# Rows of k and v for the retention heads: block transposes on VectorE and DMAs inside SBUF instead of transposes on TensorE

## The chip, the core and the metric

One NeuronCore of a Trainium2 chip runs the kernel. The metric is the device time of one execution in microseconds, the median over several runs. TensorE is called PE, VectorE DVE, ScalarE ACT, GpSimd POOL and SyncE SP, as in the profile; PEq, ACTq and SPq are the sequencers that issue an engine's instructions. The on-chip memories are SBUF (operands, 128 partitions) and PSUM (PE's results, eight banks).

## The reference, cut to what matters

Two layers run on 336 tokens: 16 learned meta tokens, 256 prompt tokens and 8 sample sequences of 8 tokens. The first layer is multi-scale retention with 8 heads, the second a gated short convolution.

```
proj = h @ w_in                                   # q, k (256 a head), v, g (512 a head)
q, k = rotary(q, pos) * dk**-0.5, rotary(k, pos)
scores = einsum('bhld,bhmd->bhlm', q, k) * dmask
out = einsum('bhlm,bhmv->bhlv', scores, v) + (q @ S) * q_decay
S_new = S * s_decay + einsum('bhmd,bhmv->bhdv', k * k_decay, v)
y = (silu(g) * group_norm(out)) @ w_out
x = layer_norm(alpha * x + y)
```

All arithmetic is float32 grade. Where the kernel multiplies on PE it splits an operand into a rounded part and a rest (names ending in `hi` and `lo`) and adds three products.

## The kernel before, in words

The retention layer runs head by head. A head has 32 **chunks**, numbered 0 to 31: chunk i is one 512 KB block of weights. Chunks 0 to 3 make q, 4 to 7 make k, 8 to 15 make the four 128-column blocks of v (two chunks each), 16 to 23 those of the gate, 24 to 31 are the output projection. The work on a chunk is a chain over four engines:

- SP loads it into one of four slots of `w_raw` (`load_chunk`, L319). It waits for `w_l`, that is until the rest of the chunk four places earlier has been made.
- ACT rounds it into one of two slots of `w_hi` (`round_chunk`, L530).
- DVE makes the rest, `w_lo = w_raw - w_hi` (`rest_chunk`, L781).
- PE multiplies (`proj`): 16 matmuls with `w_hi` (L1262, L1263), then a wait for `w_lo`, then 8 matmuls with `w_lo` (L1267).

Every engine runs its own program in the order in which it is written. On PE, ACT and DVE the function `side(i)` holds whatever else a head needs, and it stands behind chunk i: on DVE the order is `rest_chunk(i)`, `side(i)`, `rest_chunk(i+1)`; on ACT `round_chunk(i)`, `side(i)`, `round_chunk(i+1)`, except that for the i listed in `EARLY` the rounding of chunk i+1 goes ahead of `side(i)`. SP's program (`head_loads`) has the 32 loads of a head in order and, among them, small copies within SBUF (`stack_rows`, L338 and L340, for i of 17 to 25) and loads of states (L362). A wait in any of these programs holds all that follows on that engine.

PE leaves k and v with features in partitions and tokens along the free dimension. The state update needs k with tokens in partitions (**rows of k**: three groups of 128, 128 and 80 tokens, list `KEY`), and the products of scores and v need v in the same form. How the kernel before gets them:

- k: DVE multiplies the rotated k by the decay of each token (`side(9)`, L907) into `k_dec`. PE transposes it behind chunk 10: 6 transposes (L1323, recorded as L1253 with `qk_raw_or_gate`) into the banks `side3` and `side4`. ACT's `side(12)` rounds the three groups from PSUM into `k_hi` (L593), DVE's `side(12)` makes `k_lo` (L915).
- v: ACT copies each finished block from PSUM into `v_t` (`side(10)`, 12, 14, 16, L585). PE transposes them behind chunk 16: 12 transposes (L1343, recorded as L1253 with `v_t_or_y_norm`). ACT's `side(17)` copies two groups to `v_rows` (L606) and rounds all three into `v_hi` (L607); DVE's `side(17)` makes `v_lo` (L938).

PE's `side(18)` waits for `v_lo` (`vn_l`), forms the products of scores and v, and multiplies q with the states (L1385). The tile names of the trace are those given in `rb(...)` and `sb(...)`; two uses of one buffer share a name, so `qk_raw_or_gate` is also k and `k_dec`.

Of the kernel before, what the change touches and what calls it, by code (L numbers as in the profile page):

```python
# [56 lines left out]
TAB = KD_AT + T  # L57
# [4 lines left out]
SCALE_AT = (15, 16, 21, 22)  # L62
# [28 lines left out]
EARLY = (4, 9)  # L91
# [32 lines left out]
def hybrid_step(nc, x_t, w_head, w_conv, w_cout, s_in, tables, trig, consts, lnp, cw, cs_in,  # L124
                y_t, s_prompt, s_out, cs_out):
    ctx = ExitStack()
    with ctx:
# [41 lines left out]
        raws = rb("qk_raw_or_gate", [2 * DKB * T])  # L169
        vt_yn = rb("v_t_or_y_norm", [3 * DV])  # L170
# [3 lines left out]
        vq, aq = rb("v_rows", [2, DV]), rb("a_last_queries", [2, 32])  # L174

        y_f = rb("y_fold", [2, DV], F32R)
# [13 lines left out]
        k_raw = raws[:, 0:DKB * T].rearrange("p (d n) -> p d n", d=DKB)  # L190
        k_dec = raws[:, DKB * T:2 * DKB * T].rearrange("p (d n) -> p d n", d=DKB)
        gate = raws[:, 0:DVB * N].rearrange("p (d n) -> p d n", d=DVB)
        v_t = vt_yn[:, 0:DVB * T].rearrange("p (d n) -> p d n", d=DVB)
# [37 lines left out]
        p_act = count("proj_read_act", 8)  # L231
        p_dve = count("proj_read_dve", 20, 2)
        tab_in = count("tab_in")
        q_t, q_rot, q_h, q_l = count("q_temp"), count("q_rotated", 2), count("q_hi_made"), count("q_lo_made")
        qz_set, aq_set, vq_set = count("q_spread_set"), count("a_last_set", 2), count("v_rows_set", 2)
        k_t, k_rot, k_h, k_l = count("k_temp"), count("k_rotated", 2), count("k_hi_made"), count("k_lo_made")
        k_d = count("k_decayed", 1)
        sd_set = count("state_decay_set")
        sc_done, a_f, a_h, a_l = count("scores_done", 3), count("a_masked", 3), count("a_hi_made", 3), count("a_lo_made", 3)
        kt_done, kn_h, kn_l = count("k_turned", 3), count("k_rows_hi", 3), count("k_rows_lo", 3)  # L240
        ks_in, vs_in = count("k_stack_in", 8 * 16), count("v_stack_in", 8 * 16)
        kp_in, vp_in = count("k_stack_prompt_in", 4 * 16), count("v_stack_prompt_in", 4 * 16)
        vt_done, vn_h, vn_l = count("v_turned", 3), count("v_rows_hi", 3), count("v_rows_lo", 3)
# [36 lines left out]
        def sums_read(n, k):  # L280

            return (p_dve.sem, p_dve.at(HEADS - 1, 5 + k)) if n == 0 else (o_read.sem, k + 1)
# [26 lines left out]
        def w(src, slot):  # L309
            return src[:, slot, :].rearrange("p (k n) -> p k n", k=8)  # L310


        @block.sync
        def _(sp):
# [27 lines left out]
            def head_loads(h, first):  # L342
                for i in range(first, CPH):
                    load_chunk(0, h, CPH, i, w_head[h, i])
                    if i == 17:
                        sp.wait_ge(kn_l.sem, kn_l.at(h, 3))
# [36 lines left out]
        def _(pool):  # L383
# [5 lines left out]
            pool.memzero(aq[:, :, :])  # L389
            pool.memzero(k_ps[:, :].bitcast(F32))  # L390
# [70 lines left out]
            def head(h, first, last):  # L461
# [5 lines left out]
                if not last:  # L467

                    pool.wait_ge(a_f.sem, a_f.at(h, 3))
                    pool.sem_inc(passed.sem, 1)  # L470
                    pool.dma_start(tab[:, :], tables[h + 1, :, 0:TAB]).then_inc(tab_in.sem, 16)
# [49 lines left out]
        def _(act):  # L521
# [39 lines left out]
            def head(h, first, last=False):  # L561
# [7 lines left out]
                def side(i):  # L569
# [11 lines left out]
                    if 10 <= i <= 16 and i % 2 == 0:  # L581

                        g = 4 + (i - 10) // 2
                        act.wait_ge(w_lu.sem, w_lu.at(h, 2 * g + 2))
                        act.copy(v_t[:, g - 4, :], bank_p[g % 2][:, 0:T]).then_inc(p_act.sem, 1)  # L585
                    if i == 12:
                        for m in range(3):


                            rows = KEY[m][1]  # L590
                            src = (bank_r[3][0:rows, 256 * m:256 * m + 256] if m < 2 else bank_r[4][0:rows, 0:256])
                            act.wait_ge(kt_done.sem, kt_done.at(h, m + 1))
                            act.copy(k_hi[0:rows, m, :], src).then_inc(kn_h.sem, 1)  # L593
# [179 lines left out]
        def _(dve):  # L773
# [13 lines left out]
            dve.memset(y_f[:, 0, :].bitcast(F32), 0.0).then_inc(warm_set.sem, 1)  # L787
            for c in range(XC):
# [54 lines left out]
            def head(h, first, last=False):  # L843
# [29 lines left out]
                def side(i):  # L873
# [30 lines left out]
                    if i == 9:  # L904
                        dve.wait_ge(k_rot.sem, k_rot.at(h, 2))
                        dec = tab[:, KD_AT:KD_AT + T].unsqueeze(1).to_broadcast([P, DKB, T])
                        TT(k_dec, k_raw, dec, ALU.mult).then_inc(k_d.sem, 1)  # L907
                    if i == 12:
                        for m in range(3):
                            rows = KEY[m][1]  # L910
                            src = (bank_r[3][0:rows, 256 * m:256 * m + 256] if m < 2 else bank_r[4][0:rows, 0:256])

                            dve.wait_ge(kn_h.sem, kn_h.at(h, max(m + 1, 2)))
                            o, hi = k_lo[0:rows, m, :], f(k_hi[0:rows, m, :])
                            TT(o, src, hi, ALU.subtract).then_inc(kn_l.sem, 1)  # L915
# [46 lines left out]
                    if i in (23, 24):  # L962
                        for j in range(3) if i == 23 else (3,):

                            dve.wait_ge(yt_done.sem, yt_done.at(h, j + 1))
                            dve.wait_ge(p_act.sem, p_act.at(h, 5 + j))
# [274 lines left out]
        def _(pe):  # L1241
# [30 lines left out]
            pe.wait_ge(warm_set.sem, 1)  # L1272
            zeros = y_f[:, 0, :]
# [22 lines left out]
            def head(h, first, last=False):  # L1296
# [11 lines left out]
                def side(i):  # L1308
# [6 lines left out]
                    if i == 10:  # L1315

                        pe.wait_ge(k_d.sem, k_d.at(h))

                        pe.wait_ge(s_new.sem, s_new.at(h, 0))
                        for m, (t0, rows) in enumerate(KEY):  # L1320
                            bank, c0 = (bank_r[3], 256 * m) if m < 2 else (bank_r[4], 0)
                            for d in range(DKB):
                                x = turn(bank[0:rows, c0 + P * d:c0 + P * d + P], k_dec[:, d, t0:t0 + rows])  # L1323
                            x.then_inc(kt_done.sem, 1)
                    if i in (11, 13):
                        pe.wait_ge(q_l.sem, q_l.at(h))
                        pe.wait_ge(k_l.sem, k_l.at(h))
                        for m in ((0, 1), (2,))[(i - 11) // 2]:
# [9 lines left out]
                    if i == 16:  # L1338
                        pe.wait_ge(p_act.sem, p_act.at(h, 4))
                        pe.wait_ge(a_f.sem, a_f.at(h, 3))  # L1340
                        for m, (t0, rows) in enumerate(KEY):
                            for d in range(DVB):
                                x = turn(bank_r[m][0:rows, P * d:P * d + P], v_t[:, d, t0:t0 + rows])  # L1343
                            x.then_inc(vt_done.sem, 1)
                    if i == 18:

                        pe.wait_ge(vn_l.sem, vn_l.at(h, 3))
                        pe.wait_ge(a_l.sem, a_l.at(h, 3))
                        for t in range(2):
# [8 lines left out]
                    if i in (22, 23):  # L1358
# [4 lines left out]
                        else:  # L1363
                            pe.wait_ge(kn_l.sem, kn_l.at(h, 3))
# [6 lines left out]
                    if i == QS_CHUNK:  # L1371
# [15 lines left out]
                        pe.wait_ge(aq_set.sem, aq_set.at(h, 2))  # L1387
                        pe.wait_ge(vq_set.sem, vq_set.at(h, 2))
                        for m in range(2):
                            x = mm(bank_q[group[m], :], aq[:, m, :], vq[:, m, :], start=False, stop=True)  # L1390
# [16 lines left out]
                def out(i):  # L1407
# [4 lines left out]
                    def hi_rows(e):  # L1412
                        g = 12 + 2 * c + e
                        o = out_bank(c, e)[:, 0:N]
                        if g < 14:
                            pe.wait_ge(p_act.sem, p_act.at(h, g - 5))
                        elif c != 1 or e != 0:
                            pe.wait_ge(p_dve.sem, p_dve.at(h, g - 9))
# [287 lines left out]
```

## Time and profile before

| | |
|---|---|
| time, median of 3 runs | 1681.11 us (1680.73 to 1683.24) |
| span of the profiled execution, first to last instruction | 1679.0 us |
| PE, matmul | 1660.5 us busy, 99% |
| PE, weight load | 1598.1 us, 95% |
| DVE | 1028.6 us, 61% |
| ACT | 607.6 us, 36% |
| POOL | 170.8 us, 10% |
| moved by DMA | 325.25 MB, mean 194 GB/s |

The profiled execution's own time is known as its span, 1679.0 us, 2.1 us under the median of the runs; what lies around the span is not recorded separately. The time of an engine is what its instructions took together; matmuls overlap in the pipeline, so the sum of their durations is longer than the time between their starts.

### The profile page before, as it was taken

Reading aid. Unit: us, or ns where it says so; the run is one execution under the profiler, and the core shown is the slowest. Engines: PE = TensorE matmul, PEld = TensorE weight load, DVE = VectorE, ACT = ScalarE, POOL = GpSimd, SP = SyncE. Lnnn points to the kernel's source line nnn. Section 1 sums busy time; section 2 is a strip of 40 time slices with the busy share of each in tenths; the row PEclk is TensorE's granted clock in tenths of the full one; section 3 lists DMA queues with packets and bytes.
Section 4 is the critical chain, followed back from the end, with each engine's and each line's share of the span. In section 5 each row is a group of like instructions: output and inputs, shape, how many; then the busy total and the mean of one; then the engine's idle time right before and its main releaser. Section 6 shows DMA issues by size and latency. Waiting matters only on the chain.

```text
span 1679.0 us, 30207 instructions
## 1 busy us (share of the span) xinstructions
PE 1660.5 (99%) x11024; PEld 1598.1 (95%) x11024; DVE 1028.6 (61%) x1581; ACT 607.6 (36%) x863; POOL 170.8 (10%) x240
## 2 busy tenths in 40 slices
PE   9999999999999999999999999999999999999996
PEld 9989989989989999998998998999999999999995
DVE  5456556646646636655655664877766666666465
ACT  4333332333333333333333233543333434333333
POOL 1001100100100100100110110420100000000343
PEclk9999999999999999999999999999999999999998
DMA  8447737745854864864774774445754444444442
GB/s 340 152 147 263 265 127 258 281 142 199 302 168 163 283 214 157 288 238 148 263 264 126 260 280 132 138 142 166 256 168 147 142 147 153 138 151 141 150 149 100
DMA packets 97047, 325.25 MB, mean 194 GB/s; under 512 B 13168, under 2 KB 17904, under 8 KB 96960
## 3 DMA queue, kind: packets, MB, share of 16 engines
q1 hardware_dynamic: 76608, 248.71, 44.3%
q0 software_dynamic: 20352, 75.24, 13.2%
q8 instruction: 70, 1.15, 0.3%
q14 instruction: 17, 0.14, 0.0%
HBM read 275.53 MB, written 40.52 MB: 188 GB/s over the span
## 4 chain that ended last, share of the span: by engine, by line
PE 98%; ACT 1%; DVE 0%; DMA 0%; POOL 0%; issue 0%; SPq 0%; ACTq 0%; DVEq 0%; POOLq 0%
PE proj L1262 25%; PE proj L1267 25%; PE proj L1263 25%; PE proj L1422 4%; PE proj L1430 4%; PE proj L1423 4%; PE qs L1385 2%; PE side L1253 1%; PE side L1288 1%; PE side L1246 1%; PE side L1248 1%; PE side L1247 1%; PE qs L1246 0%; PE qs L1247 0%; PE qs L1248 0%; ACT residual L661 0%
## 5 line engine op out<-in xcount | busy, mean ns | idle before, releaser
L1262 PE MATMUL proj<-x_hi,w_hi 128*128 128x322 f32 (+2 forms) x2512 | 766.7, 316 | 0.1
L1263 PE MATMUL proj<-x_lo,w_hi 128*128 128x322 f32 (+2 forms) x2512 | 759.1, 313 | 0.0
L781 DVE TENSOR_TENSOR w_lo<-w_raw,w_hi 128x1024 fp32r<-128x1024 f32 x416 | 513.4, 1237 | 153.8 <-ACT w_hi L530 111.9
L530 ACT CAST w_hi<-w_raw 128x1024 fp32r<-128x1024 f32 x416 | 435.9, 1050 | 454.1 <-PE proj L1263 265.1
L1262 PEld LDWEIGHTS proj<-x_hi,w_hi 128*128 128x128 f32 x2512 | 473.8, 189 | 13.7 <-issue 11.1
L1263 PEld LDWEIGHTS proj<-x_lo,w_hi 128*128 128x128 f32 x2512 | 473.4, 188 | 0.4
L1267 PE MATMUL proj<-x_hi,w_lo 128*128 128x322 f32 (+2 forms) x2512 | 428.8, 313 | 0.3 <-DVE w_lo L781 0.3
L1267 PEld LDWEIGHTS proj<-x_hi,w_lo 128*128 128x128 f32 x2512 | 389.7, 189 | 0.5 <-DVE w_lo L781 0.5
L1422 PE MATMUL proj<-qk_or_z,w_hi 128*128 128x322 f32 x480 | 146.4, 316 | 0.2
L1423 PE MATMUL proj<-qk_or_z,w_hi 128*128 128x322 f32 x480 | 144.0, 311 | 0.0
L810 DVE SCALAR_TENSOR_TENSOR state_update<-state_update,state_decay_of_head,side 128x512 f32<-128x512 f32 x128 | 95.2, 744 | 14.4 <-PE side L1288 11.8
L1422 PEld LDWEIGHTS proj<-qk_or_z,w_hi 128*128 128x128 f32 x480 | 90.5, 189 | 5.6 <-issue 4.1
L871 DVE TENSOR_TENSOR residual<-residual,proj 128x322 f32<-128x322 f32 x120 | 58.6, 488 | 57.4 <-PE proj L1430 55.7
L1423 PEld LDWEIGHTS proj<-qk_or_z,w_hi 128*128 128x128 f32 x480 | 90.6, 189 | 0.5
L1430 PE MATMUL proj<-qk_or_z,w_lo 128*128 128x322 f32 x480 | 89.6, 311 | 0.0
L404 POOL DMA_DIRECT2D s_out<-state_update x64 | 34.1, 533 | 436.6 <-DVE state_update L810 418.0
L1262 PE MATMUL proj<-m_hi,w_hi 128*128 128x320 f32 x256 | 76.1, 311 | 0.0
L1430 PEld LDWEIGHTS proj<-qk_or_z,w_lo 128*128 128x128 f32 x480 | 75.9, 189 | 0.0
L1263 PE MATMUL proj<-m_lo,w_hi 128*128 128x320 f32 x256 | 75.6, 309 | 0.0
L1056 DVE SCALAR_TENSOR_TENSOR ln_centred<-ln_first_sum_or_mean,gain_and_bias,proj 128x320 f32<-128x320 f32 (+1 forms) x46 | 25.2, 549 | 69.0 <-ACT gain_and_bias L671 69.0
L671 ACT COPY gain_and_bias<-proj 128x2 f32<-128x2 f32 x62 | 9.9, 160 | 141.7 <-PE proj L1267 141.4
L585 ACT COPY v_t_or_y_norm<-proj 128x336 f32<-128x336 f32 x32 | 14.1, 439 | 116.8 <-PE proj L1267 116.8
(207 smaller groups left out, 1303.4 us busy)
## 6 DMA issues: line engine op xcount, KB each, us to landing
w_raw<-w_head SPq DMA_DIRECT2D x256, 512.0 KB, 4.2
w_raw<-w_conv SPq DMA_DIRECT2D x128, 512.0 KB, 3.5
state_update<-s_in POOLq DMA_DIRECT2D x64, 512.0 KB, 7.3
s_out<-state_update POOLq DMA_DIRECT2D x64, 512.0 KB, 5.0
te_for_q_or_prompt_state<-s_in SPq DMA_DIRECT2D x32, 512.0 KB, 9.2
w_raw<-w_cout SPq DMA_DIRECT2D x32, 512.0 KB, 3.5
s_prompt<-te_for_q_or_prompt_state POOLq DMA_DIRECT2D x8, 512.0 KB, 3.6
head_table<-tables POOLq DMA_DIRECT2D x8, 441.0 KB, 5.2
```

Source lines behind the costliest of these rows:

```text
L404: pool.dma_start(s_out[b, h - back], sb_[:, b % 4, :, :]).then_inc(sb_out[b % 4].sem, 16)
L530: act.copy(w_hi[:, i % SPL, :], w_raw[:, i % RAW, :]).then_inc(w_h.sem, 1)
L781: TT(w_lo[:, i % SPL, :], w_raw[:, i % RAW, :], f(w_hi[:, i % SPL, :]), ALU.subtract).then_inc(w_l.sem, 1)
L810: dve.scalar_tensor_tensor(s, s, sd_h[:, :], bank_r[1 + r][:, :], ALU.mult, add).then_inc(s_new.sem, 1)
L871: TT(a, a, out_bank(c, e)[:, 0:N], add).then_inc(p_dve.sem, 1)
L1262: mm(bank[:, 0:n], wh[:, k, :], rhs_h(k), start=(first and k == 0), stop=False)
L1263: x = mm(bank[:, 0:n], wh[:, k, :], rhs_l(k), start=False, stop=False)
L1267: x = mm(bank[:, 0:n], wl[:, k, :], rhs_h(k), start=False, stop=(last and k == 7))
L1385: mm(bank_q[group[c], :], qz[:, d, b0:b0 + 32], (sa if f else sb_)[:, c, d, :], start=(f == 1 and d == 0), stop=(f == 0 and d == 1 and c > 1))
L1422: x = mm(o, wh[:, k, P * e:P * e + P], z_hi[:, k, :], start=(k == 0), stop=False)
L1423: x = mm(o, wh[:, k, P * e:P * e + P], z_lo[:, k, :], start=False, stop=False)
L1430: x = mm(out_bank(c, e)[:, 0:N], wl[:, k, P * e:P * e + P], z_hi[:, k, :], start=False, stop=(k == DVB - 1))
```

## The change: what it does, and the diff

Rows of k and v no longer pass through PE. DVE transposes 32 by 32 blocks: k in one instruction in `side(9)`, each v block straight from PSUM in `side(10)`, 12, 14 and 16. A block transpose leaves each 32 by 32 block in its own group of 32 partitions, so 16 DMAs (`rows_in`) move the blocks to the right partitions: for each of 4 destination groups and 4 source groups one DMA of 32 partitions by 2 or 3 pieces of 256 bytes (k) or 512 bytes (v). SP issues the 16 for k ahead of the load of chunk 14, once `k_bt` says that the block transpose is done, and the 16 for v ahead of the load of chunk 21, once the last v block is turned. The landings are counted by `kr_in` and `vr_in`; ACT's `side(12)` and `side(17)` wait for all 16 before the rounding, which now reads SBUF and, for k, multiplies by the decay, a column of the smaller head table. DVE makes `k_lo` with six instructions of half the width. ACT no longer copies v or `v_rows`. `EARLY` has 17 in place of 9, so on ACT the rounding of chunk 18 goes ahead of `side(17)` and that of chunk 10 behind `side(9)`. The columns of v's weights are permuted on the host.

```diff
-SCALE_AT = (15, 16, 21, 22)
+SCALE_AT = (11, 15, 21, 22)
-EARLY = (4, 9)
+EARLY = (4, 17)
+        def rows_in(engine, dst, src, n, sem):
+            for b in range(4):
+                ms = 3 if b < 3 else 2
+                for a in range(4):
+                    engine.dma_start(dst[32 * b:32 * b + 32, 0:ms, n * a:n * a + n],
+                                     src[32 * a:32 * a + 32, b:b + 4 * ms - 3:4, :]).then_inc(sem.sem, 16)
...
             def head_loads(h, first):
                 for i in range(first, CPH):
+                    if i == 14:
+                        sp.wait_ge(k_bt.sem, k_bt.at(h))
+                        rows_in(sp, k_r, k_tr, DKB * 32, kr_in)
+                    if i == 21:
+                        sp.wait_ge(p_dve.sem, p_dve.at(h, 8))
+                        rows_in(sp, v_r, v_tr, DVB * 32, vr_in)
                     load_chunk(0, h, CPH, i, w_head[h, i])
...
# ACT, side(i)
-                    if 10 <= i <= 16 and i % 2 == 0:
-                        act.copy(v_t[:, g - 4, :], bank_p[g % 2][:, 0:T]).then_inc(p_act.sem, 1)
                     if i == 12:
+                        act.wait_ge(kr_in.sem, kr_in.at(h, kr_in.per))
                         for m in range(3):
-                            act.wait_ge(kt_done.sem, kt_done.at(h, m + 1))
-                            act.copy(k_hi[0:rows, m, :], src).then_inc(kn_h.sem, 1)
+                            act.activation(by_quarter(k_hi[0:rows, m, :], False), by_quarter(k_r[0:rows, m, :], True), ACT.Identity,
+                                           scale=tab[0:rows, KD_AT + m:KD_AT + m + 1]).then_inc(kn_h.sem, 1)
                     if i == 17:
+                        act.wait_ge(vr_in.sem, vr_in.at(h, vr_in.per))
                         for m in range(3):
-                            act.wait_ge(vt_done.sem, vt_done.at(h, m + 1))
-                            if m < 2:
-                                act.copy(vq[:, m, :], bank_r[m][:, :]).then_inc(vq_set.sem, 1)
-                            act.copy(v_hi[0:rows, m, :], bank_r[m][0:rows, :]).then_inc(vn_h.sem, 1)
+                            act.copy(v_hi[0:rows, m, :], v_r[0:rows, m, :]).then_inc(vn_h.sem, 1)
...
# DVE, side(i)
                     if i == 9:
-                        TT(k_dec, k_raw, dec, ALU.mult).then_inc(k_d.sem, 1)
+                        dve.transpose(k_tr.rearrange("p t (d e) -> p d t e", d=DKB),
+                                      k_pad.rearrange("p d (t e) -> p d t e", e=32)).then_inc(k_bt.sem, 1)
+                    if 10 <= i <= 16 and i % 2 == 0:
+                        dve.wait_ge(w_lu.sem, w_lu.at(h, i))
+                        dve.transpose(v_tr[:, :, 32 * d:32 * d + 32],
+                                      bank_p[d % 2][:, 0:TP].rearrange("p (t e) -> p t e", e=32)).then_inc(p_dve.sem, 1)
                     if i == 12:
                         for m in range(3):
-                            TT(o, src, hi, ALU.subtract).then_inc(kn_l.sem, 1)
+                            for d in range(DKB):
+                                dve.scalar_tensor_tensor(..., ALU.mult, ALU.subtract).then_inc(kn_l.sem, 1)
                     if i == 17:
                         for m in range(3):
                             dve.wait_ge(vn_h.sem, vn_h.at(h, m + 1))
-                            TT(v_lo[0:rows, m, :], bank_r[m][0:rows, :], f(v_hi[0:rows, m, :]), ALU.subtract).then_inc(vn_l.sem, 1)
+                            TT(v_lo[0:rows, m, :], v_r[0:rows, m, :], f(v_hi[0:rows, m, :]), ALU.subtract).then_inc(vn_l.sem, 1)
...
# PE, side(i)
-                    if i == 10:
-                        for m, (t0, rows) in enumerate(KEY):
-                            for d in range(DKB):
-                                x = turn(bank[0:rows, c0 + P * d:c0 + P * d + P], k_dec[:, d, t0:t0 + rows])
-                    if i == 16:
-                        for m, (t0, rows) in enumerate(KEY):
-                            for d in range(DVB):
-                                x = turn(bank_r[m][0:rows, P * d:P * d + P], v_t[:, d, t0:t0 + rows])
```

## Rows read from the trace of the kernel before

**Rows 1.** The page: span, and busy time of each engine (share, instructions).

```profile
span 1679.0 us, 30207 instructions
PE 1660.5 (99%) x11024; PEld 1598.1 (95%) x11024; DVE 1028.6 (61%) x1581; ACT 607.6 (36%) x863; POOL 170.8 (10%) x240
```

**Rows 2.** PE's waits: total us, times, longest us.

```profile
PE qs L1275 <- DVE y_fold L787: 2.0, 1, 2.0
...
PE proj L1267 <- DVE w_lo L781: 0.3, 1, 0.3
```

**Rows 3.** Chain that ended last, within one head: start us, us, what.

```profile
452.78 0.66 PE side L1253 x6
...
462.04 0.16 PE proj L1262
...
472.27 1.24 PE proj L1267 x8
...
477.06 1.31 PE side L1253 x12
...
484.31 1.17 PE proj L1267 x8
```

**Rows 4.** SP's timeline in that head: start us, us, instruction.

```profile
461.26 1.76 SPq L338 DMA_DIRECT2D k_stack<-k_hi  x3
...
482.42 0.34 SPq L319 DMA_DIRECT2D w_raw<-w_head  x1
...
483.37 0.58 SPq L340 DMA_DIRECT2D v_stack_prompt<-v_lo  x1
483.99 0.59 SPq L340 DMA_DIRECT2D v_stack_prompt<-v_hi  x1
```

**Rows 5.** Instructions of L338: ns min/median/max, first and last start; last line landing.

```profile
L338 SPq DMA_DIRECT2D k_stack<-k_lo x32: 469/588/678, 61.7 to 1007.2; - x32
...
DMA to landing us min/median/max: 2.1/3.4/5.0
```

**Rows 6.** DMA issues, windows 452.8 to 465.8 and 482.4 to 485.5: KB each, landing us.

```profile
w_raw<-w_head SPq DMA_DIRECT2D x3, 512.0 KB, 5.2
...
k_stack<-k_hi SPq DMA_DIRECT2D x4, 32.0 KB, 3.8
...
v_stack_prompt<-v_hi SPq DMA_DIRECT2D x2, 32.0 KB, 2.8
```

**Rows 7.** DVE's timeline in that head: start us, us, instruction.

```profile
446.68 0.85 DVE L907 TENSOR_TENSOR qk_raw_or_gate<-qk_raw_or_gate,head_table 128x672 f32<-128x672 f32 x1
...
479.62 1.28 DVE L938 TENSOR_TENSOR v_lo<-side,v_hi 128x512 fp32r<-128x512 f32 x2 [0.29 <-ACT v_hi L607]
481.03 1.22 DVE L781 TENSOR_TENSOR w_lo<-w_raw,w_hi 128x1024 fp32r<-128x1024 f32 x1
```

**Rows 8.** Groups of DVE and ACT instructions: busy us, mean ns.

```profile
L852 DVE TENSOR_TENSOR qk_raw_or_gate<-proj,cos_sin 128x336 f32<-128x336 f32 x8 | 4.1, 508 | 5.5 <-PE proj L1267 5.5
...
L607 ACT CAST v_hi<-side 128x512 fp32r<-128x512 f32 (+1 forms) x24 | 13.4, 605 | 0.0
...
L554 ACT ACTIVATE x_hi<-residual,ln_params 128x322 fp32r<-128x322 f32 x16 | 8.3, 557 | 0.1
```

**Rows 9.** ACT's timeline in that head: start us, us, instruction.

```profile
457.50 0.91 ACT L593 CAST k_hi<-side 128x256 fp32r<-128x256 f32 x3
458.29 1.07 ACT L530 CAST w_hi<-w_raw 128x1024 fp32r<-128x1024 f32 x1
```

**Rows 10.** Windows: us, PE, PEld, DVE, ACT, POOL busy, PE's granted clock, DMA share, GB/s.

```profile
452.80:465.80 13.00, 13.00 (x91) 13.00 (x90) 6.12 (x12) 3.76 (x8) 1.07 (x2) 1.00 1.01 395
...
1664.00:1665.00 1.00, 0.01 (x1) 0.00 (x0) 1.00 (x2) 0.00 (x0) 1.00 (x2) 1.00 0.00 0
...
1667.00:1668.00 1.00, 0.00 (x0) 0.00 (x0) 1.00 (x1) 0.00 (x0) 1.00 (x2) 0.50 0.00 0
```

**Rows 11.** PE's timeline from its first matmul: start us, us, instruction.

```profile
2.02 5.20 PE L1275 MATMUL qs<-y_fold 128*128 128x322 f32 x18 [2.02 <-DVE y_fold L787]
```

More of the change, by code:

```diff
@@ L56 @@
 KD_AT = QD_AT + NSAMP
-TAB = KD_AT + T
+TAB = KD_AT + len(KEY)
+TP = 352
+TB = TP // 32
 HALF = 1024
@@ L173, in hybrid_step @@
         qz = rb("q_spread", [DKB, 2 * 136])
-        vq, aq = rb("v_rows", [2, DV]), rb("a_last_queries", [2, 32])
-        y_f = rb("y_fold", [2, DV], F32R)
+        v_r, aq = rb("v_rows", [3, DV]), rb("a_last_queries", [2, 32])
+        y_f = rb("y_fold_or_k_rows", [2, DV], F32R)
+        k_r = y_f[:, :, :].rearrange("p a n -> p (a n)")[:, 0:3 * DK].rearrange("p (m n) -> p m n", m=3).bitcast(F32)
         sa = rb("state_for_q_or_prompt_state", [4, DKB, DV])
@@ L310, in w, with by_quarter @@
             return src[:, slot, :].rearrange("p (k n) -> p k n", k=8)
+        def by_quarter(rows, quarter_first):
+            return rows.rearrange("p (a d e) -> p a d e" if quarter_first else "p (d a e) -> p a d e", a=4, d=DKB)
+        def rows_in(engine, dst, src, n, sem):
[4 more added lines that the diff above has]
+                                     src[32 * a:32 * a + 32, b:b + 4 * ms - 3:4, :]).then_inc(sem.sem, 16)
         @block.sync
@@ L469, in head @@
                     pool.wait_ge(a_f.sem, a_f.at(h, 3))
+                    pool.wait_ge(kn_l.sem, kn_l.at(h, 6))
                     pool.sem_inc(passed.sem, 1)
@@ L787, in _ @@
             dve.memset(y_f[:, 0, :].bitcast(F32), 0.0).then_inc(warm_set.sem, 1)
+            for e in range(2):
+                dve.memset(bank_p[e][:, T:TP], 0.0).then_inc(pad_set.sem, 1)
             for c in range(XC):
@@ L910, in side @@
                             rows = KEY[m][1]
-                            src = (bank_r[3][0:rows, 256 * m:256 * m + 256] if m < 2 else bank_r[4][0:rows, 0:256])
-                            dve.wait_ge(kn_h.sem, kn_h.at(h, max(m + 1, 2)))
-                            o, hi = k_lo[0:rows, m, :], f(k_hi[0:rows, m, :])
-                            TT(o, src, hi, ALU.subtract).then_inc(kn_l.sem, 1)
+                            dve.wait_ge(kn_h.sem, kn_h.at(h, m + 1))
+                            for d in range(DKB):
+                                dve.scalar_tensor_tensor(by_quarter(k_lo[0:rows, m, :], False)[:, :, d], by_quarter(k_r[0:rows, m, :], True)[:, :, d],
+                                                         tab[0:rows, KD_AT + m:KD_AT + m + 1], by_quarter(f(k_hi[0:rows, m, :]), False)[:, :, d],
+                                                         ALU.mult, ALU.subtract).then_inc(kn_l.sem, 1)
                     if i in (13, 14):
@@ L1348, in side @@
                         pe.wait_ge(a_l.sem, a_l.at(h, 3))
+                        pe.wait_ge(aq_set.sem, aq_set.at(h, 2))
                         for t in range(2):
@@ L1363, in side @@
                         else:
-                            pe.wait_ge(kn_l.sem, kn_l.at(h, 3))
+                            pe.wait_ge(kn_l.sem, kn_l.at(h, 6))
                             pe.wait_ge(kp_in.sem, kp_in.at(h, kp_in.per))
@@ L1386, in side @@
                                        start=(f == 1 and d == 0), stop=(f == 0 and d == 1 and c > 1))
-                        pe.wait_ge(aq_set.sem, aq_set.at(h, 2))
-                        pe.wait_ge(vq_set.sem, vq_set.at(h, 2))
+                        pe.wait_ge(vr_in.sem, vr_in.at(h, vr_in.per))
                         for m in range(2):
-                            x = mm(bank_q[group[m], :], aq[:, m, :], vq[:, m, :], start=False, stop=True)
+                            x = mm(bank_q[group[m], :], aq[:, m, :], v_r[:, m, :], start=False, stop=True)
                         x.then_inc(s_q.sem, 1)
@@ L1636, in head_tables @@
         last = np.where(samp < 0, PROMPT - 1, DSEQ - 1)
-        tables[h, :, KD_AT:KD_AT + T] = np.exp((last - inner) * lg[h])
+        for m, (t0, rows) in enumerate(KEY):
+            tables[h, 0:rows, KD_AT + m] = np.exp((last - inner) * lg[h])[t0:t0 + rows]
         tables[:, :, TAB + h] = np.exp(DSEQ * lg[h])
@@ L1666 @@
     qk = HEADS * DK
-    b = blocks(w_in, 8)
+    dv = HEADS * DV
+    w_v = w_in[:, 2 * qk:2 * qk + dv].reshape(D, HEADS, 4, DVB, 32).transpose(0, 1, 3, 2, 4).reshape(D, dv)
+    b = blocks(np.concatenate([w_in[:, 0:2 * qk], w_v, w_in[:, 2 * qk + dv:]], 1), 8)
     nq, nv = qk // P, HEADS * DVB
```

59 lines of the change are left out of this document (28 added, 31 removed).

## The prediction

> **What bounds the kernel now.** I read the page first. PE's matmuls are busy for 99% of the span, DVE for 61% and ACT for 36% [rows 1], so the question is whether PE waits at all. The list of waits says no: after its first matmul PE never waits longer than 0.3 us for anybody [rows 2]. The chain that ended last runs along PE without a break, and so it prices PE's work by the distance between starts: the six transposes of k take 0.66 us of it, the twelve of v 1.31 us [rows 3], 1.97 us a head. Because PE waits for nobody, work taken from PE is worth its full time, and a delay elsewhere is free only as long as it ends before PE asks. The rest is read from the stretch of one head (452 to 485 us; the other heads repeat it): what stands between a transposed block and the moment at which PE needs something, and which queues are held meanwhile.
>
> **What the change removes.** 8 heads by 1.97 us is 15.8 us of PE [rows 3]. ACT loses four copies and two of `v_rows`, but ACT is not what PE waits for, so that counts as nothing; if it were the bound, the gain would be a few us more.
>
> **What it adds on DVE.** The block transpose of k takes the place of the multiplication at 446.68, 0.85 us for 672 columns [rows 7]; 704 columns at that rate are 0.89 us. A v block of 352 columns read from PSUM goes by the 336-column reading of PSUM, 0.51 us [rows 8], as 0.53 us. No row shows a block transpose. At half that rate k's would end 0.9 us later, at nothing 0.9 us earlier; both are small beside what follows. The four v transposes sit in DVE's idle time. The smaller head table and POOL's new wait for `kn_l` are free, since POOL comes there only after `side(20)`; PE's new wait for `aq_set` is for something made five chunks earlier. The memsets of the padding stand ahead of PE's first matmul, where it waits 2.0 us today [rows 2]: two of 16 columns, a few tenths at most, once, and left out of the sum.
>
> **What it adds on SP.** This is the term that decides. Each group of rows needs 16 DMAs, and SP issues them one after another. A load, issued after a wait, holds SP for 0.34 us, but two copies inside SBUF, one right after the other, start 0.62 us apart, and three in a row take 1.76 us [rows 4]; the median of one kind is 0.588 us, its longest 0.678 [rows 5]. The new DMAs are copies inside SBUF from 32 partitions to 32, back to back, so I take 0.62 us. The ends are 0.38 (a load and a gap of 0.04) and 0.72 (the longest and the same gap). The sixteenth DMA then starts 15 x 0.62 = 9.3 us after the first. Landing takes 2.8 us in the quiet stretch and 3.8 in the one where the DMA engines are full (share 1.01) [rows 6, 10], over the whole trace 2.1 to 5.0 [rows 5]. I take 2.9 for v and 3.8 for k. The pieces are small, but 512 KB land in 5.2 us and 32 KB in 3.8 [rows 6], so most of a landing does not depend on the size, and I add nothing for their number.
>
> The Trainium skill (DMA: Bandwidth & Descriptors, Issuing engines are not separate DMA queues) says that the time a sequencer takes to start a DMA is usually small relative to the DMA itself. By that rule the sixteen would be in flight nearly together and the whole change would be worth the 15.8 us. The rows disagree: a start is 0.62 us and sixteen of them are three times one landing.
>
> **v, where it lands on the path.** I count from the end of chunk 15, at 472.27 + 1.24 = 473.51 [rows 3].
> - Block transpose 0.53 and about 0.1 for semaphores: SP starts at +0.65. SP has nothing in front of it then, as the load of chunk 20 needs only the rest of chunk 16, made one chunk earlier.
> - Sixteenth start at +9.95, landed at +12.85.
> - ACT's first `v_hi`, 0.6 us [rows 8]; then DVE's three `v_lo`, two of which take 1.28 us [rows 7], so 1.9 for three: +15.35.
> - Queued behind `side(17)` on DVE is `rest_chunk(18)`, 1.22 us [rows 7]: +16.55.
>
> PE asks for the rest of chunk 18 before its last eight matmuls. In the trace those start at 484.31; without the v transposes (1.31) that is 484.31 - 473.51 - 1.31 = +9.49 [rows 3]. PE waits 16.55 - 9.49 = 7.1 us in each head. ACT's queue is less of a worry: rounding chunk 18 has been moved ahead of the wait. The later loads on SP have time, because PE stands still too. With the bounds of issue and landing (0.38 and 2.1; 0.72 and 5.0) the wait is 2.7 to 10.7 us.
>
> **k, the same way.** Transposed at 446.68 + 0.89 = 447.57 [rows 7], first start 447.65, sixteenth 456.95, landed 460.75. ACT's `side(12)` holds the rounding of chunk 13. Three `k_hi` took 0.91 us unscaled [rows 9]; a scaled rounding of 322 columns takes 0.56 [rows 8], so I put three at 1.2. The rounding takes 1.07 [rows 9]: 463.0. PE starts chunk 13 at 462.04, less 0.66 without the k transposes, 461.38 [rows 3]. That is a wait of 1.6 us. Bounds: none (0.38) to 4.3 us (0.72 and a landing of 5.0). Held on SP behind the sixteen is the load of chunk 14: it starts at 457.6 and lands in 5.2 us [rows 6], by 462.8, which is in front of its rounding. DVE's `k_lo`, six instructions for three, ends before ACT's rounding lets it go on.
>
> **The clock.** When PE's last matmul was over, in the window from 1664 to 1665 us, the granted clock was still 1.00; three us later it was 0.50, the lower level of 1.2 GHz [rows 10]. A wait of 7.1 us per head is longer than that. What a restart costs is bounded by nothing and by the start of the kernel, where 18 matmuls took 5.20 us [rows 11] against 18 x 0.148 = 2.7 later (eight in 1.18 [rows 3]), if that slow pace is the lower level: 2.5 us. The situation is the same, so I take 2.5 for v's wait and nothing for k's 1.6.
>
> **The sum.** 7.1 + 1.6 + 2.5 - 1.97 = 9.2 us a head, 74 us for eight. The profiled span of 1679.0 becomes 1753. The runs' median is 2.1 us above that span, so I forecast 1755 us.
>
> **Rivals.**
> - *Cheap issue.* If these DMAs cost SP what a load costs (0.38), the sixteenth start comes 5.7 us after the first and v's wait is 0.65 + 5.7 + 2.9 + 3.7 - 9.49 = 3.5 us (3.7 is ACT's and DVE's part above, 0.6 + 1.9 + 1.2), while k has none: 8 x (3.5 + 2.5 - 1.97) is 32 us, 1713; 12 us, 1693, if the clock stays up. For it: a load moves sixteen times the bytes of such a copy and still holds SP no longer [rows 4, 6]. Against: 0.588 as the median of just such copies [rows 5].
> - *The transfers are hidden: faster.* PE never waits, if the sixteenth start lies within 9.49 - 0.65 - 2.9 - 3.7 = 2.2 us of the first, 0.15 us each, and the change still gains up to 0.28 us each. Then the whole 15.8 us come back: 1665. No start of a DMA on SP in these rows is that short [rows 4]. It needs starts that overlap.
> - *Full DMA engines.* In the k stretch the DMA share is 1.01 [rows 10] and the starts could be slowed too. With 0.72 and 5.0 the waits are 10.7 and 4.3 us, the clock falls twice (5.0): 8 x (20.0 - 1.97) is 144 us, 1825. Against: the copies of 32 KB in that very stretch landed in 3.8 us [rows 6].
>
> **How the numbers follow.** I give the forecast 70%, cheap issue 13%, hidden 6% and full engines 11%. The forecast's own range is 1715 (landing 2.1, no fall of the clock, no wait for k) to 1790. The range of 1700 to 1800 leaves out the hidden case, the cheaper half of cheap issue and the dearer half of full engines, and the tail of my own case, about 20%. A measurement of this kernel tells 0.2%, 3.4 us, from no change. Slower holds 90%, faster 6%, and 4% falls within the 0.2%, out of the cheap case with short landings.
>
> **What would show it.** In the changed profile: PE waiting at L1267's successor for DVE's `w_lo`, about 7 us eight times; ACT waiting at `v_hi` for the DMA from `v_turned`; PE or its weight load waiting for `w_hi` of chunk 13, about 1.6 us; SP with blocks of 16 DMAs lasting 9 to 10 us; a granted clock of 0.50 in stretches behind chunk 18. The prediction is wrong if the blocks of 16 last under 3 us, if DVE's `rest_chunk(18)` does not stand behind the wait, or if PE's time per head falls by 2 us with no new wait.

## The result, and the profile after

The changed kernel takes 1774.84 us (median; 1773.42 to 1775.22) against 1681.06 us of the kernel before on the same chip: a ratio of 1.0554, 95% interval [1.0539, 1.0569], 93.8 us slower. The forecast was 1755 us.

The page of the changed kernel: span, busy time of each engine, and the chain that ended last by engine (answers to [rows 1]).

```profile
span 1771.8 us, 30202 instructions
...
PE 1677.1 (95%) x10880; PEld 1609.2 (91%) x10880; DVE 1045.2 (59%) x1639; ACT 592.3 (33%) x815; POOL 171.1 (10%) x241
...
PE 83%; SPq 9%; DVE 2%; DMA 2%; ACT 2%; issue 1%; POOL 0%; ACTq 0%; DVEq 0%; POOLq 0%
```

PE has 144 matmuls fewer, the transposes, and yet a longer busy time and a smaller share. The last line is the news: 9% of the path is SP's sequencer, which had no part in it before. What PE waits for (total us, times, longest; answers to [rows 2]):

```profile
PE proj L1294 <- DVE w_lo L799: 54.1, 9, 7.6
PE proj L1289 <- ACT w_hi L557: 21.8, 7, 3.8
```

L1294 is the former L1267. One of its nine waits is the 0.3 us of before; the other eight are the rests of chunk 18, 6.7 us a head. The second line is the rounding of chunk 13, 3.1 us in each of seven heads. The weight load, which asks a little earlier, waits longer for the same two:

```profile
PEld proj L1294 <- DVE w_lo L799: 56.4, 9, 7.8
PEld proj L1289 <- ACT w_hi L557: 24.9, 14, 4.1
```

What ACT waits for meanwhile:

```profile
ACT k_hi L612 <- DMA y_fold_or_k_rows<-qk_raw_or_gate: 72.5, 8, 10.3
ACT v_hi L625 <- DMA v_rows<-v_turned_or_y_norm: 71.3, 8, 9.8
```

ACT stands some 9 us a head for each group of rows. That by itself is harmless; what counts is that the rounding of chunk 13 is queued behind the first wait, and on DVE the rest of chunk 18 behind the wait for `v_hi` (91.5 us of DVE's waits). SP's timeline in one head, 470 to 525 us (start, us; answers to [rows 4]):

```profile
481.27 11.97 SPq L328 DMA_DIRECT2D y_fold_or_k_rows<-qk_raw_or_gate  x16
...
511.46 10.29 SPq L328 DMA_DIRECT2D v_rows<-v_turned_or_y_norm  x16
```

All heads together, the DMAs of the tile of v's rows (ns min/median/max, then the landings; answers to [rows 5, 6]):

```profile
L328 SPq DMA_DIRECT2D v_rows<-v_turned_or_y_norm x128: 585/598/1402, 71.1 to 1106.4; - x128
...
DMA to landing us min/median/max: 1.8/1.9/2.9
```

The same for the tile of k's rows:

```profile
L328 SPq DMA_DIRECT2D y_fold_or_k_rows<-qk_raw_or_gate x128: 596/600/1602, 44.7 to 1077.0; - x128
...
DMA to landing us min/median/max: 1.8/4.5/7.6
```

The chain that ended last in that head shows both groups on the path (start, us, what):

```profile
483.94 1.00 SPq L328
484.99 1.29 SPq L328
...
492.64 2.62 DMA y_fold_or_k_rows<-qk_raw_or_gate
...
496.59 0.94 ACT w_hi L557
...
501.23 1.85 PE proj L1294 x8
...
521.15 1.85 DMA v_rows<-v_turned_or_y_norm
523.02 0.62 ACT v_hi L625
523.67 1.09 DVE v_lo L965 x2
...
525.49 1.22 DVE w_lo L799
526.75 2.51 PE proj L1294 x8
```

The last line is also the clock's: eight matmuls with `w_lo` take 2.51 us where they took 1.17 before [rows 3], and 1.85 us at 501.23, behind k's wait. Windows of that stretch (us, busy PE, PEld, DVE, ACT, POOL; granted clock; DMA share; GB/s; answers to [rows 10]):

```profile
480.00:493.00 13.00, 13.00 (x88) 13.00 (x87) 7.00 (x9) 2.10 (x2) 3.18 (x6) 1.00 0.90 291
...
498.00:500.00 2.00, 2.00 (x12) 2.00 (x12) 1.90 (x7) 0.84 (x3) 0.00 (x0) 0.76 1.03 422
500.00:502.00 2.00, 2.00 (x9) 2.00 (x8) 1.47 (x3) 0.72 (x1) 0.00 (x0) 0.50 1.03 418
502.00:504.00 2.00, 2.00 (x15) 1.99 (x14) 0.67 (x2) 0.18 (x2) 0.00 (x0) 0.88 0.85 265
...
526.00:528.00 2.00, 1.25 (x5) 1.25 (x6) 1.90 (x3) 0.00 (x0) 0.00 (x0) 0.50 0.08 8
528.00:530.00 2.00, 2.00 (x8) 1.82 (x8) 0.00 (x0) 0.00 (x0) 0.00 (x0) 0.56 0.80 285
```

The clock falls to the lower level, 1.2 GHz, behind both waits, though PE is working again when it does so behind the first. What it takes is estimated by the sum over the windows of length by lost share. In this head that is 2 x 0.24 + 2 x 0.50 + 2 x 0.12 = 1.7 us behind k's wait, and 1.25 x 0.50 + 2 x 0.44 = 1.5 us behind v's, from PE's start at 526.75. Other heads differ; all eight are counted with `e7_busy` below.

### The profile page after: what moved, and what is told of

Read it like the earlier page. It is cut to its first block, busy times and chain, and to the rows that moved or that the text cites. A ratio compares the mean times of both kernels' runs of the same rounds, so it can differ in the third digit from the quotient of the medians.

```text
span 1771.8 us, 30202 instructions
## 1 busy us (share of the span) xinstructions
PE 1677.1 (95%) x10880; PEld 1609.2 (91%) x10880; DVE 1045.2 (59%) x1639; ACT 592.3 (33%) x815; POOL 171.1 (10%) x241
## 3 DMA queue, kind: packets, MB, share of 16 engines
q0 software_dynamic: 20352, 73.88, 12.5%
## 4 chain that ended last, share of the span: by engine, by line
PE 83%; SPq 9%; DVE 2%; DMA 2%; ACT 2%; issue 1%; POOL 0%; ACTq 0%; DVEq 0%; POOLq 0%
PE proj L1294 21%; PE proj L1289 20%; PE proj L1290 20%; SPq L328 8%; PE proj L1434 4%; PE proj L1442 4%; PE proj L1435 4%; PE qs L1398 2%; DMA y_fold_or_k_rows<-qk_raw_or_gate 1%; DVE w_lo L799 1%; DMA v_rows<-v_turned_or_y_norm 1%; PE side L1316 1%; PE side L1273 1%; DVE v_lo L965 1%; PE side L1274 1%
## 5 line engine op out<-in xcount | busy, mean ns | idle before, releaser
L1289 PEld LDWEIGHTS proj<-x_hi,w_hi 128*128 128x128 f32 x2512 | 479.3, 191 | 37.4 <-ACT w_hi L557 24.9
L1294 PE MATMUL proj<-x_hi,w_lo 128*128 128x322 f32 (+2 forms) x2512 | 440.5, 319 | 54.1 <-DVE w_lo L799 54.1
L1290 PEld LDWEIGHTS proj<-x_lo,w_hi 128*128 128x128 f32 x2512 | 478.7, 191 | 0.4
L1294 PEld LDWEIGHTS proj<-x_hi,w_lo 128*128 128x128 f32 x2512 | 399.8, 193 | 56.4 <-DVE w_lo L799 56.4
L965 DVE TENSOR_TENSOR v_lo<-v_rows,v_hi 128x512 fp32r<-128x512 f32 (+1 forms) x24 | 15.1, 686 | 91.5 <-ACT v_hi L625 91.5
```

The costliest lines, as they stand in the source:

```text
L1289: mm(bank[:, 0:n], wh[:, k, :], rhs_h(k), start=(first and k == 0), stop=False)
L1290: x = mm(bank[:, 0:n], wh[:, k, :], rhs_l(k), start=False, stop=False)
L1294: x = mm(bank[:, 0:n], wl[:, k, :], rhs_h(k), start=False, stop=(last and k == 7))
```

## The experiments

Times of the kernel before on the same chips were 1680.86 to 1681.14 us. Line numbers shift by a few between the kernels. Each result without an interval is one run.

**Which half costs what.** `e1_k_one`: one of k's 16 DMAs is left; `e2_v_one`: one of v's.

```diff
-            for b in range(4):
+            for b in range(4 if n == 128 else 1):
...
-                for a in range(4):
+                for a in range(4 if n == 128 else 1):
...
```

This is e1: k's pieces have n = 64 and v's n = 128. In e2 the test is `n == 64`. Expected of the first:

> Of the 16 DMAs that bring k's rows to their partitions only the first is issued (ACT waits for that one); the other rows of k stay what they were, so that much of the computation is left out. v's 16 stay. Theory (SP's serial issue is what PE waits for): k's wait of about 3 us a head and the fall of the clock behind it go, v's stay: 1775 - 8 x (3.1 + 1.7) = about 1737 us. Rival (the new work on DVE and ACT, strided and scaled, holds the queues): that work is unchanged, so 1765 to 1775. Rival (the bytes): cannot be told apart here, see e3_small.

Expected of the second:

> The same for v: one DMA of the 16, the other rows of v left out; k's 16 stay. Theory: v's wait of 6.8 us a head and about 1.4 us of slow clock behind it go: 1775 - 8 x 8.2 = about 1709 us. Rival (work on DVE and ACT): 1765 to 1775.

Measured: 1738.73 us and 1702.03 us. PE's waits in e1, then in e2:

```profile
PE proj L1295 <- DVE w_lo L800: 55.6, 9, 8.0
```

```profile
PE proj L1290 <- ACT w_hi L558: 22.4, 7, 4.6
```

Each kernel keeps one wait and loses the other. The rows of k cost 1774.8 - 1738.7 = 36.1 us, those of v 72.8 us, together 108.9: the 93.8 us of the change and the 15.8 that the transposes gave back are 109.6. The two groups hardly touch each other. The work on DVE and ACT is the same in both runs, so it is not what costs. The first time is 2 us from what was expected, the second 7 us below it: the lower clock behind v's wait costs more than the 1.4 us a head that went into it (see `e7_busy`).

**Bytes or starts.** `e3_small`: all 32 DMAs with a quarter of each piece.

```diff
-                    engine.dma_start(dst[32 * b:32 * b + 32, 0:ms, n * a:n * a + n],
+                    engine.dma_start(dst[32 * b:32 * b + 32, 0:ms, n * a:n * a + n // 4],
...
```

> All 32 DMAs of a head are issued, but each moves a quarter of its bytes (pieces of 64 and 128 bytes in place of 256 and 512); three quarters of the rows of k and v are left out. Theory (issue): the time stays, 1765 to 1775, with the starts on SP still 0.6 us apart and v's wait on PE still 6.5 to 7 us a head. Rival (the transfers and their landing set the wait): landing and spacing shrink, 1735 or less.

Measured: 1767.91 us, as expected. The starts of v's DMAs in its trace, then those of k's, to be set beside the change's:

```profile
L328 SPq DMA_DIRECT2D v_rows<-v_turned_or_y_norm x128: 585/599/1568, 70.4 to 1100.9; - x128
```

```profile
L328 SPq DMA_DIRECT2D y_fold_or_k_rows<-qk_raw_or_gate x128: 596/600/1786, 44.1 to 1071.4; - x128
```

A quarter of the bytes changes no start, and the time by 7 us. Nor does the number of pieces: the last four DMAs of each sixteen move two pieces per partition in place of three, and in the change their starts take 0.60 us like the others (v's in the head above: 0.61, 0.60, 0.60, 0.60). What costs is the number of DMAs in a row.

**The clock by itself.** `e7_busy`: the change, and useless matmuls into a bank that is free then, 18 before chunk 13 and 40 before the rests of chunk 18, so that PE works through its waits.

```diff
+                    def fill(n):
...
+                        for _ in range(n):
+                            mm(bank_q[:, 0:N], xh[:, 0, 0:P], xh[:, 1, CUT:T], start=True, stop=True)
+                    if i == 13 and not first:
+                        fill(18)
...
```

> The change as it is, with matmuls of no use put into PE's waits, into a bank that is unused there: 18 ahead of chunk 13 (heads 1 to 7) and 40 ahead of the w_lo part of chunk 18. They fill the waits without outlasting them. Theory (a part of the loss is the clock at 1.2 GHz behind each wait): the granted clock stays 1.00 and 20 to 28 us come back: 1747 to 1755. Rival (the waits alone make up the loss): 1770 to 1778.

Measured: 1750.12 us, mean granted clock 0.996 where the change has 0.969 (before: 0.996). That is 1774.8 - 1750.1 = 24.7 us less, as expected. The same work of PE, timed in both traces, says how it is spread. In the fifth head, from the first matmul of chunk 13 to that of chunk 14, then from the last eight matmuls of chunk 18 to the product of q and the states; the change first:

```profile
643.39:650.05 6.66, 6.66 (x28) 6.66 (x29) 3.83 (x9) 1.57 (x3) 0.00 (x0) 0.56 0.91 328
673.64:678.41 4.77, 4.77 (x18) 4.01 (x18) 1.15 (x2) 0.00 (x0) 0.00 (x0) 0.70 0.47 148
```

Then e7, with the granted clock at 1.00:

```profile
634.10:638.16 4.06, 4.06 (x28) 4.05 (x29) 3.44 (x8) 1.57 (x3) 0.00 (x0) 1.00 1.02 404
661.79:665.25 3.46, 3.46 (x17) 2.77 (x18) 1.14 (x2) 0.00 (x0) 0.00 (x0) 1.00 0.62 171
```

So here the lower clock cost 2.6 us behind k's wait and 1.3 behind v's. Over all heads it is 1.4 to 2.6 us behind k's (12.5 in seven heads) and 1.3 to 2.5 behind v's (15.7 in eight), 28.2 us together. The time gives 24.7; in e7 the clock still fell once, behind a wait of 1.9 us, at a cost of 1.5. With the weight load's waits the two halves come to 24.9 + 12.5 = 37.4 us for k and 56.4 + 15.7 = 72.1 for v, against 36.1 and 72.8 in e1 and e2.

**Taking what PE needs out of the queue.** `e4_rounding_first`: on ACT the rounding of chunk 13 goes ahead of `side(12)`, on DVE the rests of chunks 13 and 18 ahead of `side(12)` and `side(17)`. `e5_order`: besides, PE forms the products of scores and v behind that of q and the states, which needs no v.

```diff
-EARLY = (4, 17)
+EARLY = (4, 12, 17)
+REST_EARLY = (12, 17)
...
# DVE
+                        if i in REST_EARLY:
+                            rest_chunk(0, h, CPH, i + 1)
                         side(i)
...
# PE, e5 only: the block "if i == 18" (scores times v) moved behind the q * states products
```

> The reordering on ACT and DVE alone (rounding of chunk 13, rests of chunks 13 and 18 ahead of the waits), PE's order as in the change; nothing left out. Theory: the next wait is then PE's for v_lo ahead of the products of scores and v, 14.8 - 10.7 = 4.1 us a head, 1.6 us for the rounding of chunk 14 as in e5_order, and about 1.4 us of slow clock: 1681 + 8 x (4.1 + 1.6 + 1.4 - 1.97) = 1722 us. Rival (only w_lo of chunk 18 mattered): 1670 to 1685.

> All DMAs as in the change, nothing left out. Only the order of waits changes: ACT rounds chunk 13 ahead of side(12), DVE makes the rests of chunks 13 and 18 ahead of side(12) and side(17), and PE's side(18) multiplies q with the states before the products of scores and v. Theory (the wait costs only because weights queue behind it): v_lo ends about 14.8 us after chunk 15 and PE asks for it at 10.7 + 4.4 = 15.1, k has time until its copies at chunk 17, so PE waits nowhere and the 15.8 us of transposes come back: 1665 us (1662 to 1670). Rival (the added work or the contention of DMAs itself costs): 1700 or more.

Measured: e4 1728.18 us; e5 1682.11 us (1678.68 to 1687.72), ratio 1.0006 [0.9995, 1.0018]. e4 came 6 us above the 1722 expected, e5 missed its range: 93 us are gone, but the last 16 are not. PE's waits in e4, then in e5:

```profile
PE side L1276 <- DVE v_lo L966: 36.5, 8, 5.2
```

```profile
PE proj L1292 <- ACT w_hi L558: 12.4, 7, 2.7
PE side L1276 <- DVE v_lo L966: 2.4, 5, 0.7
```

The order on PE takes v's wait from 4.6 us a head to 0.3 (the weight load's from 4.8 to 1.2). What stays is the rounding of another chunk, for which PE waited 9.1 us in e4 already. The chain of e5 names it:

```profile
460.31 4.01 DMA y_fold_or_k_rows<-qk_raw_or_gate
464.34 0.52 ACT k_hi L613
...
465.42 1.13 DVE k_lo L941 x4
...
467.23 0.30 ACT a_hi L621
467.62 1.05 ACT w_hi L558
```

With the rounding of chunk 13 moved ahead, the next in the queue, that of chunk 14, is late: it stands behind the rounding of the scores, these behind DVE's `k_lo`, and that behind k's rows.

**k's part later.** `e6_k_later`: ACT's and DVE's work on k's rows moves from `side(12)` to `side(14)`, behind the scores (the early 12 goes, the 17 stays); six of the copies of k's parts that follow it on SP move behind the load of chunk 21.

```diff
-                    if i == 12:
+                    if i == 14:
                         act.wait_ge(kr_in.sem, kr_in.at(h, kr_in.per))
...
-KS_AT = {17: (0, 1, 2), 18: (3, 4, 5), 19: (6, 7), 20: (8, 9), 21: (10, 11)}
+KS_AT = {17: (0, 1, 2), 18: (3, 4, 5), 21: (6, 7, 8, 9, 10, 11)}
```

> As e5_order, nothing left out, but the rounding of k's rows and its rest stand in side(14) behind the scores instead of in side(12), on ACT and on DVE, and six copies for the state update move from behind the loads of chunks 19 to 21 to behind that of chunk 21, so that they don't delay v's DMAs. Theory: in e5_order PE waited 12.4 us for the rounding of chunk 14, which stood behind the scores, which stood behind k; with k behind the scores that goes and 2 to 3 us of waiting for v_lo stay: 1667 us (1664 to 1671), faster than before. Rival (the new work costs on its own): 1679 or more.

Measured: 1686.75 us (1684.66 to 1690.97), ratio 1.0041 [1.0029, 1.0053], another miss. Its chain:

```profile
597.20 5.36 DMA w_raw<-w_head
602.65 1.05 ACT w_hi L558
```

It is chunk 14 again, now by SP's queue: its load goes out behind k's sixteen starts (12.81 us) and lands 5.36 us later. PE waits 8.0 us in all for `w_hi` and 9.0 us for `v_lo`; why the second grew from 2.4 is not shown.

**Small DMAs behind the loads.** `e8_two_queues`: k's DMAs in parts of 6, 5 and 5 behind the loads of chunks 14, 15 and 16; all copies of k's parts behind the load of 21; of v's DMAs ten on SP and six on ACT's own queue. `e9_sp_alone`: the same with v's sixteen on SP.

```diff
-                    if i == 14:
-                        rows_in(sp, k_r, k_tr, DKB * 32, kr_in)
                     load_chunk(0, h, CPH, i, w_head[h, i])
+                    if i in (14, 15, 16):
+                        rows_in(sp, k_r, k_tr, DKB * 32, kr_in, (range(6), range(6, 11), range(11, 16))[i - 14])
...
# ACT, side(17), e8
+                        act.wait_ge(p_dve.sem, p_dve.at(h, 8))
+                        rows_in(act, v_r, v_tr, DVB * 32, vr_in, range(10, 16))
```

> As e6_k_later, nothing left out, with the DMAs placed anew: k's 16 in three parts behind the loads of chunks 14, 15 and 16 instead of all ahead of chunk 14 (whose load was late in e6_k_later), all 12 copies for the state update of k behind the load of chunk 21, and of v's 16 DMAs ten issued by SP and six by ACT, which stands idle then. Theory (serial issue on one queue and what is queued behind it): no load is late, v's rows land about 9.5 us after chunk 15 in place of 12.6, PE waits nowhere: 1666 us (1663 to 1670). Rival (something of the new work costs by itself, however it is placed): 1678 or more.

> The same with all 16 DMAs of v on SP. Theory: only v's rows come later, 12.6 us after chunk 15, so PE waits about 1 us a head for v_lo as in e6_k_later and nowhere else: 1674 us (1670 to 1678), 8 us above e8_two_queues. Rival (ACT's issues cost as much as they save, or k's placing was not the cause in e6_k_later): both alike, or 1682 and more.

Measured: 1702.04 us (ratio 1.0126 [1.0109, 1.0143]) and 1703.16 us (1.0134 [1.0117, 1.0151]). Both missed, for one reason, in e8's chain:

```profile
467.95 8.42 DMA y_fold_or_k_rows<-qk_raw_or_gate
...
477.70 0.94 ACT w_hi L559
```

The loads are on time, but a copy started right behind them lands 8.42 us after its start, and the rounding of chunk 15 stands behind the wait for it: 22.3 us of PE's waits. In e8 PE has no wait for v's rows any more. The two times lie 1.1 us apart where 8 were expected.

**No urgent work behind either wait.** `e10_k_at_17`: as e8, with the work on k's rows in `side(17)`, between ACT's start of its six DMAs and its wait for v's rows, where ACT and DVE stood still anyway. ACT's copy into the buffer that k's rows share then waits for `k_lo`. `e11_k17_sp`: the same with v's sixteen on SP. `e12_pe_order_kept`: e10 with scores times v ahead of q and the states again, as in the change.

```diff
-                    if i == 14:
...
                     if i == 17:
                         act.wait_ge(p_dve.sem, p_dve.at(h, 8))
                         rows_in(act, v_r, v_tr, DVB * 32, vr_in, range(10, 16))
+                        act.wait_ge(kr_in.sem, kr_in.at(h, kr_in.per))
...
                         act.wait_ge(vr_in.sem, vr_in.at(h, vr_in.per))
```

> Everything is computed. As e8_two_queues (k's DMAs in parts behind the loads of chunks 14, 15 and 16, v's ten on SP and six on ACT, scores times v behind the product of q and the states), but ACT's rounding of k's rows and DVE's rest of them now stand in side(17), between ACT's start of its six DMAs and its wait for the rows of v, where both engines would otherwise stand still. Theory (the DMAs cost nothing by themselves; what costs is the work that is queued behind a wait for them): nothing that PE needs soon is queued behind the rows of k any more, so the 22.3 us of waits for w_hi in e8 go, no wait for v appears, and the kernel comes near 1681 - 15.8 = 1665 us; 1664 to 1670. Rival (the small DMAs among the loads delay the loads themselves, or take SP's time, wherever the wait stands): PE still waits some 20 us for w_hi, 1685 to 1702. A second rival: the rest of k on DVE (1.7 us) ahead of the rest of v makes v late by that much, 8 x 1 to 2 us, 1675 to 1682.

> Everything is computed. As e10_k_at_17, but all sixteen DMAs of v are issued from SP, as in the change. Theory: the rows of v then land some 4 us later than with two queues, and what is left of a wait is what e9_sp_alone showed on PE for v (2.1 us for w_lo and 9.2 us on the weight load in all): 1668 to 1677. If sixteen starts in a row on SP are the whole matter, as the prediction had it for the change, the wait is back at several us a head: above 1690.

> Everything is computed. As e10_k_at_17, but on PE the products of scores and v stand again where the change has them, ahead of the product of q and the states. The question is whether the two queues for v have already made the new order on PE needless. In the trace of e10 the last rest of v ends at 478.64 and PE has finished chunk 18 at 478.38, so by the theory (a wait costs what it lacks of the moment at which the engine asks) PE would lack 0.3 us per head, half a microsecond with the weight load that asks first: 8 x 0.3 to 0.6 us over 1665.9, 1668 to 1671. Rival: the order on PE is what carries v (between e4 and e5, with sixteen starts on SP, it was worth 4.3 us of waiting per head), then 1690 or more.

Measured: e10 1665.86 us (1665.82 to 1667.64), ratio 0.9911 [0.9895, 0.9926]; e11 1668.23 us, 0.9922 [0.9908, 0.9935]; e12 1678.82 us (1674.71 to 1680.31), 0.9979 [0.9970, 0.9989]. e10 and e11 came as expected, e12 did not. e10 is 15.2 us (0.9%) faster than the kernel before, and e11 close behind. The page of e10:

```profile
span 1664.2 us, 30224 instructions
```

ACT's timeline in one head of e10 (start, us, in brackets the idle time before):

```profile
470.33 4.07 ACTq L329 DMA_DIRECT2D v_rows<-v_turned_or_y_norm  x6
474.61 1.31 ACT L623 ACTIVATE k_hi<-y_fold_or_k_rows,head_table 128x256 fp32r<-128x256 f32 x3 [3.32 <-issue]
476.10 1.67 ACT L628 CAST v_hi<-v_rows 128x512 fp32r<-128x512 f32 x3 [0.18 <-DMA v_rows<-v_turned_or_y_norm]
```

The 3.32 us ahead of `k_hi` are ACT's own six starts, not a wait for k's rows, and for v's it waits 0.18 us. The DMAs are those of the change in number and bytes, at 0.60 us a start; PE waits for none of them.

e12 was expected at 1668 to 1671 and came at 1678.8. The windows by head show why. In five heads the weight load waits 0.6 to 0.8 us for `v_lo`, near what was worked out from e10's trace; in three it waits 2.1, 2.2 and 2.8 us. The chain in the last of these, and the windows behind it:

```profile
348.80 4.11 DMA v_rows<-v_turned_or_y_norm
```

```profile
355.00:357.00 2.00, 1.47 (x6) 1.21 (x7) 1.58 (x2) 0.86 (x1) 0.00 (x0) 0.94 0.18 49
357.00:359.00 2.00, 2.00 (x9) 1.01 (x11) 0.18 (x2) 0.00 (x0) 0.00 (x0) 0.50 0.12 33
359.00:361.00 2.00, 2.00 (x16) 0.43 (x12) 0.00 (x0) 0.00 (x0) 0.00 (x0) 0.71 0.31 51
```

The last of v's DMAs landed in 4.11 us where the median is 2.0, and the wait of 2.8 us brought the lower clock. In a second such head the landing took 3.54 us; in the third a start on ACT's queue lasted 1.97. The clock cost 2 x 0.06 + 2 x 0.50 + 2 x 0.29 = 1.7 us here. Three times that and the weight load's 10.2 us of waits are 15.3; the span is 14.5 us longer than e10's. So this plan, which has no slack, pays twice for a late landing: the wait and the clock behind it. The order on PE gives that slack: q and the states take 3.57 + 0.84 us in e10's chain.

## Why the prediction was right, point by point

The mechanism came as forecast: sixteen starts in a row on SP, and what PE needs queued behind the wait for the last of them. v's side came nearly to the number. The time is 20 us above the forecast because both of k's terms were too small; the range of 1700 to 1800 was wide enough to hold that.

- **Removed: 15.8 us.** e10 does the same work on PE without the waits and gains 15.2 us.
- **A start on SP: 0.62 us.** 0.60 and a gap of 0.04. v's burst took 10.29 us, the sixteenth start came 521.15 - 511.46 = 9.7 us after the first (forecast 9.3). A median landing is 1.9 us, so sixteen starts are five landings long. The Trainium skill (DMA: Bandwidth & Descriptors, Issuing engines are not separate DMA queues) calls the time to start a DMA usually small relative to the DMA itself. Here 0.60 us stand against 1.9. In the same section the Trainium skill says that starting DMAs on several engines saves only the time to start them. e10 against e11 agrees: six starts moved to ACT save 2.4 us of the kernel.
- **v's wait: 7.1 us a head.** 6.7. From first start to the end of the rest of chunk 18 it was 526.71 - 511.46 = 15.25 us, forecast 15.9: the landing was 1.9 instead of 2.9, the starts 0.4 longer, the rest as worked out. The order of the queue, `v_hi`, `v_lo`, `rest_chunk(18)`, is in the chain line by line.
- **k's wait: 1.6 us a head; measured 3.1. This term was too small.** The forecast took v's pace, but in this stretch (DMA share 0.90) single starts lasted 1.00 and 1.29 us, in other heads up to 1.60. In the seven heads with a wait the sixteenth start came on average 11.5 us after the first (11.4 in the head shown; forecast 9.3), and the last landing took 3.1 us (2.62; forecast 3.8). Together that is 1.5 us more than forecast, the whole difference. I had put slow starts and long landings together into one rival, full DMA engines (0.72 and 5.0); only the starts came, 0.76 us apart.
- **The clock: 2.5 us a head, behind v alone; measured 2.0 behind v on average and 1.8 in each of seven heads behind k, 28.2 us in all by PE's pace and 24.7 by e7's time, forecast 20. The step "nothing for k's 1.6" failed**: behind k's waits the clock fell in all seven heads, and e12 shows it behind 2.1 to 2.8 us.
- **The sum.** By the weight load's waits, 56.4 + 24.9 + 28.2 - 15.8 = 93.7 us; the span grew by 92.8. Forecast were 56.8 + 12.8 + 20 - 15.8 = 74. Of the 20 us between forecast and time, k's wait gave 12 (24.9 - 12.8) and its clock another 12.5; v's clock took 4 back (15.7 instead of 20). For the 1790 at the upper end of the forecast's own range the prediction shows no working.
- **The rivals.** Cheap issue is out (0.60 us, whatever the bytes). The hidden case is not what this program does, but its time, 1665, is what e10 reaches, and with starts no shorter. The condition that I wrote for it, starts of 0.15 us, was one way only; the other is to have nothing PE needs queued behind the wait.

## What to carry to other kernels

A chain of small DMAs is priced by the starts of the engine that issues them, number times 0.6 us, and by what is queued behind the engine that waits for the last. Before paying that price, list for each queue (SP, ACT, DVE, PE) what stands behind the wait and when PE asks for it, and look at the next item after each move: here each repair brought up the next item. e4 freed chunk 13 and left the rounding of chunk 14 late, e6 freed that rounding and left the load of chunk 14 late, e8 freed the load and made chunk 15 late. Move the wait to where its engine stands still anyway, and leave some microseconds of slack, since in e12 the last landing took about twice its median in two heads of eight, and a stall of PE, where PE is the bottleneck, can cost the clock as well.

## What was not expected of the hardware

- A start of a copy inside SBUF costs SP 0.60 us with all and with a quarter of its bytes (e3), and now and then 1.0 to 2.0 us, among them 1.00 and 1.29 in one burst where the DMA share is 0.90. Two queues start side by side: in e10 ten on SP took 6.42 us, six on ACT 4.07 in the same time.
- A copy of 32 partitions lands in 1.8 us at best, in a median of 4.5 in the stretch with the loads, and in a median of 7.3 when it is started right behind loads of 512 KB (e8; 8.42 in the chain shown).
- The granted clock fell to the lower level behind waits of 1.9 to 3.8 us (e7, e12, and k's in the change), in part only when PE was at work again, and not behind those of 0.6 to 0.8 us (e12) or behind one of 2.2 us (e5, at 468 us, where it stayed at 1.00). In the change each fall cost PE 1.3 to 2.6 us.
- DVE's block transpose of 128 x 704 takes 0.90 us and of 128 x 352 from PSUM 0.55, the price that the multiplications of the same size suggested (0.89 and 0.53).
